# Two mixer layers on eight cores: gating of linear attention ahead of the query rotation, one norm chain for both, two buffers for masked scores

## What was changed

The masked scores of linear attention get a buffer for each pair of token tiles (`intra[0]`, `intra[1]`). The second one lies where `k_end` was, so GpSimd zeroes it in each layer once `k_end` has been transposed, and VectorE masks the second pair of scores between the third and the fourth state update. The factors of the query norm and of the linear-attention norm are computed in one `rsqrt` chain over 32 columns (the first step in two halves, as the scales differ). VectorE gates the linear-attention output before it rotates the queries. TensorE transposes all nope queries and then the roped ones, and ScalarE copies them in that order.

```diff
--- before.py
+++ after.py
@@ -234,7 +234,7 @@
     z_t = place("z_t", [P, 2, S], kb(4))
     l_t = place("l_t", [P, 2, S], kb(8))
     ke_tok = place("ke_tok", [P, 2, T, P], kb(73))
-    intra = place("intra", [P, 2, GH * P], kb(77))
+    intra = [place(f"intra{tp}", [P, 2, GH * P], kb(77 if tp == 0 else 53)) for tp in range(2)]
     ytmp = place("ytmp", [P, 2, S], kb(81))
     states = place("states", [P, NCH, 2, GDV], 0)
     o_g = place("o_g", [P, T, S], kb(8))
@@ -312,9 +312,9 @@
     DEN, NMX, RD = 160, 200, 240
     MX2, LSE, AL, SUM2, SLOPE, HEAD_SHIFT = 280, 300, 320, 340, 350, 360
     MEM_SS, MEM_RS, SV_SS, SV_RS, OWN_SS, OWN_RS, OWN_REST = 370, 374, 378, 380, 382, 384, 386
-    KPS, QS, RQ = 448, 464, 480
+    KPS = 448
+    QS, GLA_SS, RQ, GLA_RS = 528, 544, 560, 576
     HALF, TRG = 500, 512
-    GLA_SS, GLA_RS = 400, 416
 
 
     def tile_columns(t):
@@ -765,7 +765,7 @@
                     for tt in range(2):
                         for m in range(2):
                             h = 2 * m + par
-                            nc.tensor.matmul(quarters(both[par], tt, m), quarters(intra[:, par, :], tt, m),
+                            nc.tensor.matmul(quarters(both[par], tt, m), quarters(intra[tp][:, par, :], tt, m),
                                              v_g[:, 2 * tp + tt, h * P:(h + 1) * P],
                                              start=(tt == 0 and m == 0), stop=False, skip_group_check=True)
                 pe.wait_ge(sems["gla_state"], at("gla_state", l, 4 * tp + 3))
@@ -814,11 +814,11 @@
             pe.wait_ge(sems["k_roped"], at("k_roped", l))
             for m in range(2):
                 turn_roped("krT", k_r, m, 0)
+            for h in range(MH):
+                pe.wait_ge(sems["q_normed"], at("q_normed", l, h // 2))
+                transposes(("qnT", l, h), [(q_m[:, t, h, 0:NOPE], (t - t0) * P) for t in range(t0, T)])
+            pe.wait_ge(sems["q_roped"], at("q_roped", l))
             for m in range(2):
-                pe.wait_ge(sems["q_normed"], at("q_normed", l, m))
-                for h in (2 * m, 2 * m + 1):
-                    transposes(("qnT", l, h), [(q_m[:, t, h, 0:NOPE], (t - t0) * P) for t in range(t0, T)])
-                pe.wait_ge(sems["q_roped"], at("q_roped", l))
                 turn_roped("qrT", q_r, m, t0)
 
             for b in range(2):
@@ -1267,8 +1267,7 @@
                     act.mark("y_hi", l, h))
 
             turned = ([("kn", h, k_nt) for h in range(MH)] + [("kr", m, k_rt) for m in range(2)]
-                      + [("qn", 0, q_nt), ("qn", 1, q_nt), ("qr", 0, q_rt), ("qn", 2, q_nt), ("qn", 3, q_nt),
-                         ("qr", 1, q_rt)])
+                      + [("qn", h, q_nt) for h in range(MH)] + [("qr", m, q_rt) for m in range(2)])
             for what, h, dst in turned:
                 if what == "kn":
                     gla_hi(h)
@@ -1503,7 +1502,7 @@
             dve.wait_ge(sems["psum_ready"], at("psum_ready", *key))
             return bank(key)
 
-        def rsqrt(n, scale, sig, first=0, ss=SS, to=RS, rest=-0.5 * EPS, part_=slice(0, P)):
+        def rsqrt(n, scale, sig, first=0, ss=SS, to=RS, rest=-0.5 * EPS, part_=slice(0, P), then=None):
 
 
 
@@ -1512,6 +1511,10 @@
             dve.wait_ge(*dve.last)
             v.tensor_scalar(w, st[part_, ss + first:ss + first + n], -0.5 * scale, rest, ALU.mult,
                 ALU.add).then_inc(sems["dve_step"], dve.mark("dve_step"))
+            if then is not None:
+                dve.wait_ge(*dve.last)
+                v.tensor_scalar(st[:, RV + n // 2:RV + n], st[:, ss + n // 2:ss + n], -0.5 * then, rest, ALU.mult,
+                    ALU.add).then_inc(sems["dve_step"], dve.mark("dve_step"))
             dve.wait_ge(*dve.last)
             v.tensor_scalar(rs.bitcast(I32), w.bitcast(I32), 1, None,
                 ALU.logical_shift_right).then_inc(sems["dve_step"], dve.mark("dve_step"))
@@ -1675,7 +1678,7 @@
 
 
         dve.wait_ge(*dve.last)
-        v.memset(intra[:, :, :], 0.0).then_inc(sems["dve_step"], dve.mark("dve_step"))
+        v.memset(intra[0][:, :, :], 0.0).then_inc(sems["dve_step"], dve.mark("dve_step"))
         for l in range(DEPTH):
             nm = ("norm", l)
             t0 = FIRST_TILE[l]
@@ -1813,16 +1816,18 @@
                 for par in range(2):
                     ps = bank_of("gs", l, tp, par)
                     if tp > 0:
-                        dve.wait_ge(sems["psum_ready"], at("psum_ready", "go", l, tp - 1, par))
+                        dve.wait_ge(sems["pool_step"], at("pool_step", "intra", l))
                     dve.wait_ge(sems["const"], at("const", "gla_mask"))
                     dve.wait_ge(*dve.last)
-                    v.copy_predicated(intra[:, par, :], gla_mask[:, :, :].rearrange('p h s -> p (h s)'),
+                    v.copy_predicated(intra[tp][:, par, :], gla_mask[:, :, :].rearrange('p h s -> p (h s)'),
                         ps).then_inc(sems["gla_intra"], dve.mark("gla_intra", l, tp, par, frees=("gs", l, tp, par)))
 
             intra_keep(0)
 
             for ch in range(NCH - 1):
                 tp, tt, cc = ch // 4, (ch // 2) % 2, ch % 2
+                if ch == 3:
+                    intra_keep(1)
                 ps = bank_of("gu", l, tp, cc)
                 for m in range(2):
                     upd = ps[:, (2 * tt + m) * P:(2 * tt + m + 1) * P]
@@ -1837,7 +1842,6 @@
                         v.scalar_tensor_tensor(out=states[:, ch + 1, m, :], in0=states[:, ch, m, :],
                             scalar=e_b[:, m, ch * GCH + GCH - 1:ch * GCH + GCH], in1=upd, op0=ALU.mult,
                             op1=ALU.add).then_inc(sems["gla_state"], dve.mark("gla_state", l, ch + 1, frees=fr))
-            intra_keep(1)
 
             for i in range(4):
                 tp, par = i // 2, i % 2
@@ -1873,30 +1877,19 @@
             for b in range(2):
                 for t in range(t0, T):
                     dve.wait_ge(sems["q_copied"], at("q_copied", l, b, t))
-            rsqrt(16, 1.0 / QK, ("head_rs", "q", l), ss=QS, to=RQ)
-            lo_until(blocks[("wog", l, 0)][1][0])
-            rsqrt(16, 1.0 / GDV, STEP, ss=GLA_SS, to=GLA_RS)
+            rsqrt(32, 1.0 / QK, ("head_rs", "q", l), ss=QS, to=RQ, then=1.0 / GDV)
             dve.wait_ge(*dve.last)
             v.tensor_tensor(o_g[:, :, :].rearrange('p t (h d) -> p (t h) d', h=GH), o_g[:, :,
                 :].rearrange('p t (h d) -> p (t h) d', h=GH), st[:, GLA_RS:GLA_RS + 16].unsqueeze(2).to_broadcast([P,
                 16, GDV]), ALU.mult).then_inc(sems["og_norm"], dve.mark("og_norm", l))
             lo_until(blocks[("wog", l, 1)][1][0])
-            q_pe = q_m[:, t0:T, :, NOPE:QK]
-            for b in range(2):
-                dve.wait_ge(sems["q_normed"], at("q_normed", l, b))
-            dve.wait_ge(*dve.last)
-            v.tensor_tensor(q_pe, q_pe, headg[:, l, 0, :].unsqueeze(1).unsqueeze(1).to_broadcast(
-                [P, n_t, MH, ROPE]), ALU.mult).then_inc(sems["dve_step"], dve.mark("dve_step"))
-            rotate(q_r[:, t0:T, :, :], q_pe, MH, ("q_roped", l), angle0=0 if l == 0 else T, tiles=n_t,
-                   halves=(q_rope_a, q_rope_b))
-            lo_until(blocks[("wog", l, 1)][1][0] + 1)
 
             def gla_lo(h):
                 dve.wait_ge(sems["y_hi"], at("y_hi", l, h))
                 split_lo(("y_split", l, h), a_lo[:, h, :], ytmp[:, h % 2, :], a_hi[:, h, :])
 
             for h in range(GH):
-                ps = bank_of("goT", l, h)
+                ps = bank_of("goT", l, h, look=0)
                 dve.wait_ge(sems["silu_g"], at("silu_g", l, h))
                 dve.wait_ge(*dve.last)
                 for cols in (slice(0, S),) if l == 0 else (slice(1, 2 * P, 2), slice(2 * P, S)):
@@ -1907,6 +1900,15 @@
                     gla_lo(h - 1)
             gla_lo(GH - 1)
 
+            q_pe = q_m[:, t0:T, :, NOPE:QK]
+            for b in range(2):
+                dve.wait_ge(sems["q_normed"], at("q_normed", l, b))
+            dve.wait_ge(*dve.last)
+            v.tensor_tensor(q_pe, q_pe, headg[:, l, 0, :].unsqueeze(1).unsqueeze(1).to_broadcast(
+                [P, n_t, MH, ROPE]), ALU.mult).then_inc(sems["dve_step"], dve.mark("dve_step"))
+            rotate(q_r[:, t0:T, :, :], q_pe, MH, ("q_roped", l), angle0=0 if l == 0 else T, tiles=n_t,
+                   halves=(q_rope_a, q_rope_b))
+            lo_until(blocks[("wog", l, 1)][1][0] + 1)
 
             for b in range(2):
                 residual(("wog", l), b, range(t0, T))
@@ -2273,6 +2275,10 @@
         pool.wait_ge(*pool.last)
         g.iota(classes[:, :].bitcast(I32), [[-1, P]], base=P, channel_multiplier=1).then_inc(sems["const"],
             pool.mark("const", "block2"))
+        for l in range(DEPTH):
+            lo_until(blocks[("gg", l)][-1][0] + 1)
+            pool.wait_ge(sems["psum_ready"], at("psum_ready", "keT", l, 1))
+            g.memset(intra[1][:, :, :], 0.0).then_inc(sems["pool_step"], pool.mark("pool_step", "intra", l))
```

(24 more changed lines are left out.)

## The computation

```python
def gla_mix(q, k, v, log_a, norm_g):                 # linear attention, chunks of 64
    ...
    q_dec = qc * jnp.exp(b)
    k_inv = kc * jnp.exp(-b)
    k_end = kc * jnp.exp(b_last - b)
    a_intra = jnp.where(causal, jnp.einsum('bhnik,bhnjk->bhnij', q_dec, k_inv), 0.0)
    o_intra = jnp.einsum('bhnij,bhnjv->bhniv', a_intra, vc)
    chunk_update = jnp.einsum('bhnjk,bhnjv->bhnkv', k_end, vc)
    ...                                  # scan: state = decay * state + update
    o_inter = jnp.einsum('bhnik,bhnkv->bhniv', q_dec, state_prev)
    o = (o_intra + o_inter).transpose(0, 2, 3, 1, 4).reshape(B, S, GLA_HEADS, GLA_DV)
    o = rmsnorm(o.astype(q.dtype), norm_g)
    return o.reshape(B, S, GLA_WIDTH)

# in each of the two layers of the first block
    o_gla = o_gla * jax.nn.silu(g_gate)
    q = (rmsnorm(c_q, mla_q_norm_g[l]) @ w_uq[l]).reshape(B, S, MLA_HEADS, MLA_QK)
    ...
    q = rmsnorm(q, q_head_g[l])
    k = rmsnorm(k, k_head_g[l])
    q = jnp.concatenate([q[..., :MLA_NOPE], apply_rope(q[..., MLA_NOPE:], cos, sin)], axis=-1)
    k = jnp.concatenate([k[..., :MLA_NOPE], apply_rope(k[..., MLA_NOPE:], cos, sin)], axis=-1)
    o_mla = block_causal_attention(q, k, v) * jax.nn.silu(m_gate)
    x = x + jnp.concatenate([o_gla, o_mla], axis=-1) @ w_out[l]
```

## The kernel as it stood

| | before |
|---|---|
| time, median of 3 runs | 757.59 us (755.57 to 758.62) |
| profiled execution: its time, its span on the slowest core | 760.3 us, 758.2 us |
| TensorE matmul busy | 686.8 us (91%) |
| VectorE, ScalarE, GpSimd busy | 376.3, 313.8, 130.6 us |
| granted TensorE clock, 162 to 179 us (end of the gate product to start of `wog`, layer 0) | 0.72 |
| the same, 126 to 162 us | 1.00 |

### One profiled run, no edit

How to read it: one execution, slowest core, us unless ns; L and a number is a source line. 1 busy time by engine, 2 the same in 40 slices (tenths; PEclk the granted TensorE clock), 3 DMA queues, 4 the chain that set the end, 5 groups by cost and what they waited for, 6 DMA issues and landing times.

```text
span 758.2 us, 9410 instructions; the slowest of 8 cores (749.1 to 758.2 us)
## 1 busy us (share of the span) xinstructions
PE 686.8 (91%) x3507; PEld 502.6 (66%) x3507; DVE 376.3 (50%) x827; ACT 313.8 (41%) x627; POOL 130.6 (17%) x85
## 2 busy tenths in 40 slices
PE   3999998979998989999899898879999997998875
PEld 3788787868755889978788665668856755332212
DVE  5886665593375533407549447564674452300003
ACT  4534366675163453226477536254262232200001
POOL 0957323002022064332400201000000000000000
PEclk9999999997999989999999799989999999888887
DMA  8443223122022043321624401956789999999993
GB/s 232 110 143 107 77 65 96 56 83 75 8 50 54 0 109 89 89 69 27 162 62 125 134 1 37 253 153 167 246 217 314 306 280 273 289 259 294 291 290 112
DMA packets 73487, 110.01 MB, mean 145 GB/s; under 512 B 7150, under 2 KB 37858, under 8 KB 73442
## 3 DMA queue, kind: packets, MB, share of 16 engines
q1 hardware_dynamic: 73442, 109.41, 50.5%
HBM read 109.13 MB, written 0.26 MB: 144 GB/s over the span
## 4 chain that ended last, share of the span: by engine, by line
PE 66%; DVE 15%; DMA 6%; ACT 5%; SPq 4%; issue 3%; DVEq 0%; ACTq 0%
PE psum L637 40%; PE psum L880 8%; SPq L2285 4%; PE psum L601 3%; DMA w_late<-in_w_gate_up 3%; PE psum L898 2%; PE psum L833 2%; PE psum L835 2%; DVE w_lo L1486 2%; PE psum L666 2%; PE psum L668 2%; PE psum L667 2%; PE psum L855 1%; ACT w_hi L1084 1%; DMA w_rings<-in_w_gate_up 1%
## 5 line engine op out<-in xcount | busy, mean ns | idle before, releaser
L2226 POOL TENSOR_TENSOR w_lo<-w_raw,w_hi 128x1024 fp32r<-128x1024 f32 (+3 forms) x43 | 99.5, 2337 | 269.3 <-ACT w_hi L1084 269.3
L637 PE MATMUL psum<-a_hl,w_hi 128*128 128x512 f32 (+2 forms) x480 | 140.7, 379 | 2.4 <-DVE a_hl L1544 2.4
L637 PE MATMUL psum<-w_hi,a_hl 128*128 128x512 f32 (+2 forms) x432 | 134.5, 392 | 2.7 <-DVE a_hl L1544 2.7
L637 PEld LDWEIGHTS psum<-w_hi,a_hl 128*128 128x128 f32 x432 | 94.0, 231 | 14.4 <-POOL w_lo L2226 1.9
L637 PEld LDWEIGHTS psum<-a_hl,w_hi 128*128 128x128 f32 x480 | 89.7, 195 | 18.7 <-DVE a_hl L1544 2.0
L637 PE MATMUL psum<-a_hl,w_lo 128*128 128x512 f32 (+2 forms) x240 | 90.8, 378 | 0.0
L637 PE MATMUL psum<-w_lo,a_hl 128*128 128x512 f32 (+2 forms) x216 | 84.5, 391 | 0.0
L1084 ACT ACTIVATE w_hi<-w_raw 128x1024 fp32r<-128x1024 f32 (+3 forms) x58 | 57.5, 1021 | 15.7 <-DMA w_raw<-in_w_in 13.2
L637 PEld LDWEIGHTS psum<-w_lo,a_hl 128*128 128x128 f32 x216 | 50.0, 231 | 5.1
L637 PEld LDWEIGHTS psum<-a_hl,w_lo 128*128 128x128 f32 x240 | 46.8, 195 | 7.7
L2179 DVE TENSOR_TENSOR f_prod<-psum,f_silu 128x128 f32<-128x128 f32 x11 | 3.2, 292 | 91.1 <-ACT f_silu L1457 91.1
(11 more groups left out here) (381 smaller groups left out, 1255.6 us busy)
## 6 DMA issues: line engine op xcount, KB each, us to landing
w_raw<-in_w_in SPq DMA_DIRECT2D x33, 512.0 KB, 4.8
w_raw<-in_w_out SPq DMA_DIRECT2D x14, 512.0 KB, 4.5
a_raw<-in_w_gate_up SPq DMA_DIRECT2D x18, 256.0 KB, 8.4
w_late<-in_w_gate_up SPq DMA_DIRECT2D x18, 256.0 KB, 8.0
w_rings<-in_w_down SPq DMA_DIRECT2D x9, 512.0 KB, 11.3
w_more<-in_w_in SPq DMA_DIRECT2D x7, 512.0 KB, 8.4
w_raw<-in_w_in SPq DMA_DIRECT2D x7, 448.0 KB, 4.7
w_first<-in_w_in SPq DMA_DIRECT2D x6, 512.0 KB, 6.7
```

The lines of the kernel that those rows point to most:

```text
L637: ins = nc.tensor.matmul(ps, lhs, rhs, start=(first and k == 0 and i == 0), stop=(final and k == total - 1 and i == 2))
L2226: g.tensor_tensor(w_lo[:, ring_row(u), 0:kk * n_], raw_view(u), w_hi[:, ring_row(u), 0:kk * n_].bitcast(F32), ALU.subtract).then_inc(sems[ ...
```

## On the chip

The edit hardly moved the run time (+0.45%).

The change made the kernel slower: 761.0 us (758.4 to 762.47, 14 runs) against 757.48 us (755.57 to 759.33, 14 runs), a ratio of 1.0045 with a 95% interval of 1.0032 to 1.0059. The profiled execution took 762.05 us, with a span of 760.2 us on its slowest core.

The account below looks back on a forecast made before the run. TensorE was taken as back to back except at hand-overs to VectorE. Gains of 4.0 us (layer 0) and 3.4 (layer 1) sum to 7.4, or 750.2 us; 1.5 us off for weight loads gives 751.7 us, range 748.5 to 757.0.

Parts of the forecast that it names:

- the memset on GpSimd: GpSimd's zeroing of the second score buffer: runs beside TensorE and should cost nothing.
- the gating of the output: VectorE in layer 0, after the splits: gating starts near 161.6 us and takes about 6 us.
- First place: Layer 0's second linear-attention outputs, waiting 1.99 us for masked scores: earlier mask leaves 0.6 us for states, gains about 1.3 us.
- Second place: Layer 0's turned-key transposes, waiting 4.34 us for banks: gating before rotation; output product near 175.0 instead of 179.0 us.
- The joint norm chain: VectorE: one chain of 32 columns costs about what one of 16 does; output norm starts 2.5 us sooner.
- The rotation: VectorE in layer 0, after gating: takes 5.6 us, until about 173.3 us; the roped queries wait for it.
- The tail: Last slices, DMA nine tenths busy, TensorE waiting for weights: most gain passes, less 1.5 us for loads that can't come sooner.

## Review

### Why the prediction was wrong

The prediction was 751.7 us, a gain of 6 us; the kernel takes 761.0 us, 3.5 us more than before. Two terms of its sum failed: the memset on GpSimd, put at nothing, cost about 7.5 us, and the gating of the output, put at 6 us, took 8.0; and the sum had no term for where the new wait lies.

**The main cause: GpSimd's memset, said to run beside TensorE at no cost, stalls the weight stream of layer 0.** The memset itself takes 0.95 us, but in GpSimd's program it stands ahead of the next low-part splits and waits for the transposes of `k_end`. So three splits begin at 115.66 instead of 104.76 us, a weight load goes out 10.6 us later, ScalarE's rounding waits for it in front of the last gate, and TensorE waits 4.20 us for the bank that this gate frees. After that wait TensorE's granted clock also falls: over the stretch from the `k_end` transposes to the `ukv` product it is 0.81 (median of the cores) where it was 1.00, and the 16 first matmuls with masked scores take 3.29 us where they took 2.05. TensorE's rows of core 0, before and after:

```profile
...
117.81 2.05 PE L768 MATMUL psum<-v_g,intra 128*128 128x128 f32 x16
...
```

```profile
...
122.00 1.12 PE L756 MATMUL psum<-v_g,ke_tok 64*64 64x128 f32 x8 [4.20 <-ACT silu_g L1200]
...
125.06 3.29 PE L768 MATMUL psum<-v_g,intra 128*128 128x128 f32 x16
...
```

With these three splits moved ahead of the wait and all else as in the change, the kernel takes 755.59 us, 0.9946 of the kernel before, where the change has 1.0045: the place of the memset costs about 1% (1.0045 / 0.9946 = 1.0099), or 7.5 us. The ratio of 0.9946 is 753.4 us on the 757.48 us of the kernel before, 1.7 us above the forecast. The Trainium skill says in "Perfetto Trace Analysis", section "Tensor Engine Instruction (MATMUL, LD_WEIGHTS)", that ScalarE, VectorE and GpSimd take their instructions strictly in order. By that rule a wait holds back all that stands behind it, ready or not, and this trace agrees twice: at GpSimd's memset and at ScalarE's rounding.

**First place, the earlier mask: the mechanism and the size were right, where nothing stalls.** The forecast was a gain of 1.3 us a layer, with a wait of 0.6 us for the last states. With the three splits moved ahead, layer 0's stretch from `k_end` to `ukv` goes from 13.3 to 12.0 us, and TensorE waits 0.34 and 0.25 us, 0.59 in all, for the states. In layer 1 the change itself gets it too, and more: 14.9 to 12.0 us. There the granted clock of that stretch was 0.89 before on seven of the eight cores (on the eighth, at 1.00, it took 13.3 us) and is 1.00 after on all. So 1.3 us is the wait and the rest the clock. With only the buffers, and the splits ahead, the kernel takes 752.81 us (0.9926, 0.9902 to 0.9950), the best of the parts.

**Second place, gating before rotation: this step failed.** The forecast was that VectorE gates from 161.6 to 167.6 us and has rotated by 173.3 us. With the gate product's end moved up by the 1.3 us of the first place, from 162.3 to 161.0 us, gating would start 0.6 us behind it and the output product, at 175.0 us, 14.0 us behind it, where the core that the forecast was read off (core 0) had 16.7 us. The joint norm chain did its part: VectorE started the norm of the output 7.0 us before the end of the gate product (161.78 and 168.77 us), where it had been 3.7 us, so it was for TensorE's transposes that VectorE then waited (1.93 us), and gating began at 169.40 us, 0.6 us behind the product. But gating took 8.0 us, not 6:

```profile
...
169.40 1.65 DVE L1896 SCALAR_TENSOR_TENSOR ytmp<-psum,gains,silu_g 128x512 f32<-128x512 f32 x2 [1.93 <-PE psum L601]
172.98 0.69 DVE L1545 TENSOR_TENSOR a_hl<-ytmp,a_hl 128x512 fp32r<-128x512 f32 x1 [1.93 <-ACT a_hl L1266]
...
177.55 1.23 DVE L1907 TENSOR_TENSOR q_m<-q_m,headg 128x1024 f32<-128x1024 f32 x1
...
```

```profile
...
163.93 5.63 ACT L1254 ACTIVATE q_m<-q_m,st 128x192 f32<-128x192 f32 x16
169.47 1.53 ACT L1259 ACTIVATE silu_m<-psum 128x512 f32<-128x512 f32 x3
...
171.85 0.58 ACT L1259 ACTIVATE silu_m<-psum 128x512 f32<-128x512 f32 x1
172.32 0.62 ACT L1266 ACTIVATE a_hl<-ytmp 128x512 fp32r<-128x512 f32 x1
...
```

The first low part (`a_hl`) waits 1.93 us, to 172.98, for ScalarE, which is still scaling the queries until 169.5 us and applying `silu_m` until 172.4, and only then rounds the first gated head. In the old order ScalarE had been through with that and idle for 4.94 us when the first gated head came:

```profile
...
170.94 0.63 ACT L1266 ACTIVATE a_hl<-ytmp 128x512 fp32r<-128x512 f32 x1 [4.94 <-DVE ytmp L1903]
...
```

The rotation starts at 177.55 us and takes 5.6 us, as forecast, and TensorE, with nothing else to do, waits 5.57 us for it. The output product starts 16.0 us behind the gate product on that core; the 2.0 us more than forecast are those of the gating. TensorE now waits longer in that stretch than before: 0.69 and 0.76 us for gated banks and then 5.57 us, where it had waited 4.34 + 0.43 + 0.30 us; but the transposes ahead of the long wait are faster (1.04 us for the eight of the roped keys, which took 1.94 behind the old wait).

Part of the forecast gain was a matter of the core, too. Before, the stretch took 16.7 us on core 0 and two others, and 15.7 to 15.9 us on the other five; after, it takes 16.0 or 16.1 us on all. On the median core layer 0 goes from 15.8 to 16.1 us: nothing gained. Layer 1 gains 1.6 us.

**A cost that the sum left out: where the wait lies.** The old waits stood ahead of the key transposes, and in layer 0 the low clock after them fell mostly on the transposes of keys and queries. The new wait stands right ahead of the output product. The windows table of the first eight microseconds of that product in layer 0, before and then after:

```profile
...
core 0: us, PE busy (x) PEld busy (x) DVE busy (x) ACT busy (x) POOL busy (x), PEclk, DMA share, GB/s
179.00:187.00 8.00, 8.00 (x35) 6.75 (x34) 0.00 (x0) 3.16 (x5) 4.74 (x2) 0.96 0.18 49
...
```

```profile
...
core 0: us, PE busy (x) PEld busy (x) DVE busy (x) ACT busy (x) POOL busy (x), PEclk, DMA share, GB/s
184.80:192.80 8.00, 8.00 (x28) 6.52 (x27) 0.00 (x0) 2.62 (x4) 4.72 (x2) 0.73 0.47 134
...
```

The granted clock is 0.96 before and 0.73 after; TensorE is busy all the time in both and gets through 35 matmuls before and 28 after. In layer 1 the difference is smaller, 0.88 before and 0.83 after on the median core. From the output product to the next norm the layers are longer by 2.0 and 2.3 us. With TensorE kept busy through that wait by repeated transposes (in the kernel with the splits moved) the clock there is 1.00 and the two stretches fall from 84.7 and 72.9 to 83.2 and 71.5 us, where the kernel before has 83.2 and 70.9, which shows that most of it is the clock. The DMA engines also move more in those eight microseconds than before, 134 GB/s instead of 49, but with TensorE kept busy they move 136 and it gets through 37 matmuls, so that isn't the cause. The Trainium skill, "TensorE: Matmul & The Clock Gate", section "What's actually happening", describes the two levels, 1.2 and 2.4 GHz, and that activity lifts the throttle and idleness brings it back; the trace agrees, with transposes of 1.97 us for eight behind the wait and 1.04 us without it.

**The reorder in all:** alone, without the buffers, it measures 1.0013 (0.9999 to 1.0027), no gain. The buffers alone, with the memset where the change has it, measure 1.0009 (0.9988 to 1.0029). Both together are at 1.0045. The product of the two is 1.0022, and the three intervals are wide enough to leave open whether they add up worse together than singly.

**The tail**, of which the forecast said that most of a gain passes through it, is not settled by these traces. On the median core TensorE is 4.1 us late at the end of layer 1 (501.7 against 497.7 us) and then ends its last matmul 0.6 us earlier (746.4 against 747.0 us). But the timed loss is 3.5 us, and on the slowest core the span is 2.0 us longer (760.2 against 758.2). The profiled execution of the kernel before took 760.3 us, 2.8 us above the median of its 14 timed runs, and that of the changed kernel 762.05 us, 1.05 us above its own, so the two traces understate the loss by 1.8 us. The rest of the difference isn't explained.

### What to carry to other kernels

Before putting a small instruction on an engine that looks idle, ask what it waits for, and what stands behind it in that engine's program: here the wait ahead of a 0.95 us memset held three splits back by 11 us, and with them a load, a rounding and a PSUM bank, and the cure was to move three instructions ahead of the wait. When a reorder trades one wait for another, price the new one by the slowest of the engines that feed it (ScalarE's queue, not just VectorE's), and look at what follows it: here an idle stretch of 5.57 us right ahead of a long product cost twice, once as the wait and once as a lower clock, 1.4 to 1.5 us a layer.

### What was not expected of the hardware

Useless work paid: repeating the four (in layer 1 three) transposes of one head ten times over in each layer took nothing from the path of seven of the eight cores (on the median core the stretch from the gate product to the output product of layer 0 went from 16.1 to 15.3 us) and gave back about 1.5 us a layer behind it by the clock. On the eighth core, where the transposes of the keys had come late, it ran past the wait and the stretch took 17.3 us: here the filler was free only where it was shorter than the wait. The kernel with the filler and the moved splits had the lowest time of all, 749.91 us, but it ran on another chip, and its ratio of 0.9853 has an interval of 0.9763 to 0.9942.
